# First latent layer: where x blocks 2 and 3 are loaded, turned and normed

## What was changed

Blocks 2 and 3 of x (tiles 8 to 15) are requested only once the fourth w_ada slice is in. Their transposes move on TensorE from between `pe_mod` 1, 2 and 3 to behind the z products of blocks 0 and 1; their copies, squares and norms follow on ScalarE and VectorE. The z products of blocks 1 and 2 are cut in two halves, with the sum of squares of the next block between them. The event that ends the load stage comes after the transposes of block 3.

```diff
         pe_mod(M, pe, 0, "all", 0, 4)
         pe_stats(M, pe, lay.tag, bufs, 0)
         pe_mod(M, pe, 1, "all", 0, 4)
-        pe_load_x(M, pe, lay, 2)
+        pe_stats(M, pe, lay.tag, bufs, 1)
         pe_mod(M, pe, 2, "all", 0, 4)
-        pe_stats(M, pe, lay.tag, bufs, 1)
-        pe_load_x(M, pe, lay, 3)
-        M.psum_full.here(("end", st))
         pe_mod(M, pe, 3, "all", 0, 4)
         pe_z(M, pe, lay, 0)
-        pe_stats(M, pe, lay.tag, bufs, 2)
-        pe_z(M, pe, lay, 1)
-        pe_stats(M, pe, lay.tag, bufs, 3)
-        pe_z(M, pe, lay, 2)
+        for b in (1, 2):
+            pe_load_x(M, pe, lay, b + 1)
+            pe_z(M, pe, lay, b, 0, 4)
+            pe_stats(M, pe, lay.tag, bufs, b + 1)
+            pe_z(M, pe, lay, b, 4, 4)
+        M.psum_full.here(("end", st))
         pe_z(M, pe, lay, 3)
...
         act_rstd(M, act, g, bufs, 0)
-        act_load_x(M, act, lay, 2)
         act_square(M, act, g, bufs, 1)
         act_rstd(M, act, g, bufs, 1)
-        act_load_x(M, act, lay, 3)
         act_scale(M, act, lay, bufs, 0)
-        act_square(M, act, g, bufs, 2)
         act_scale(M, act, lay, bufs, 1)
         act_gate(M, act, lay, 0)
-        act_rstd(M, act, g, bufs, 2)
-        act_square(M, act, g, bufs, 3)
-        act_scale(M, act, lay, bufs, 2)
-        act_gate(M, act, lay, 1)
-        act_rstd(M, act, g, bufs, 3)
-        act_scale(M, act, lay, bufs, 3)
-        act_gate(M, act, lay, 2)
+        for b in (1, 2):
+            act_load_x(M, act, lay, b + 1)
+            act_square(M, act, g, bufs, b + 1)
+            act_gate(M, act, lay, b, 0, 4)
+            act_rstd(M, act, g, bufs, b + 1)
+            act_scale(M, act, lay, bufs, b + 1)
+            act_gate(M, act, lay, b, 4, 4)
         act_gate(M, act, lay, 3)
...
     if lay.sample:
-        dve_mod(M, dve, 0)
-        dve_mod(M, dve, 1)
-        dve_load_x(M, dve, lay, 2)
-        dve_mod(M, dve, 2)
-        dve_load_x(M, dve, lay, 3)
-        dve_mod(M, dve, 3)
+        for i in range(4):
+            dve_mod(M, dve, i)
     stage_begins(M, dve, before)
     for b in range(lay.nblk):
+        if b >= 2:
+            dve_load_x(M, dve, lay, b)
         dve_norm(M, dve, lay, bufs, b)
...
     M.const_loaded.here("all")
-    sp_load_x(M, sp, first, M.xd[0], 4, first.ntile)
+    sp_load_x(M, sp, first, M.xd[0], 4, 8)
+    sp.wait_ge(M.w_loaded[1], M.w_loaded[1].at(("ada", 3)))
+    sp_load_x(M, sp, first, M.xd[0], 8, first.ntile)
```

## The program it belongs to

```python
def rms_norm(x, g):
    xf = x.astype(jnp.float32)
    y = xf * lax.rsqrt(jnp.mean(xf * xf, axis=-1, keepdims=True) + EPS)
    return (y * g.astype(jnp.float32)).astype(x.dtype)

mod_s = (jax.nn.silu(c) @ w_ada[l] + b_ada[l])[:, None, :]
sh_s, sc_s, g_s = jnp.split(mod_s, 3, axis=-1)
h = rms_norm(x, norm_g) * (1.0 + scale) + shift
proj = h @ w_in                       # its last 1024 columns are z
mix = jnp.concatenate([oa, ob, oc], axis=-1) * jax.nn.silu(z)
```

## The kernel as it stood

| | before |
|---|---|
| median of 3 runs | 3360.83 us |
| lowest run | 3354.79 us |
| profiled execution | 3363.38 us |
| its span, slowest core | 3361.8 us |
| TensorE busy | 3030.3 us, 90% |
| VectorE busy | 1628.7 us, 48% |
| ScalarE busy | 1999.4 us, 59% |
| TensorE share of the chain that ended last | 68% |
| DMA share of that chain | 7% |

### Its profile

One profiled execution on the slowest core, in us unless ns is written; L12 is line 12 of the kernel. 1 busy time (PEld: TensorE's weight loads), 2 busy tenths in 40 slices (PEclk: granted clock), 3 DMA queues, 4 the chain that ended last, 5 costly groups with the idle time before them and its releaser, 6 DMA issues.

```text
span 3361.8 us, 70523 instructions; the slowest of 8 cores (3349.5 to 3361.8 us)
## 1 busy us (share of the span) xinstructions
PE 3030.3 (90%) x26768; PEld 1780.0 (53%) x26768; DVE 1628.7 (48%) x4072; ACT 1999.4 (59%) x2668; POOL 329.3 (10%) x512
## 2 busy tenths in 40 slices
PE   3989999998999999999999999999996979888887
PEld 3545555545556554456556444555554635455463
DVE  2355554344555535355653525556353453535445
ACT  3537777652777775267779435777845544445353
POOL 0112000001300000130000013100000101010110
PEclk8989999999999999999999999999998989898998
DMA  9422224215221122411113240211024736365462
GB/s 205 60 31 25 25 25 50 42 26 75 33 25 24 21 34 40 70 24 25 18 23 52 40 68 3 22 13 16 14 63 124 104 63 85 62 79 92 47 110 66
DMA packets 285353, 169.82 MB, mean 51 GB/s; under 512 B 168544, under 2 KB 276320, under 8 KB 282976
## 3 DMA queue, kind: packets, MB, share of 16 engines
q0 software_dynamic: 228544, 99.11, 25.7%
q1 hardware_dynamic: 56480, 66.20, 6.3%
HBM read 230.81 MB, written 33.55 MB: 79 GB/s over the span
## 4 chain that ended last, share of the span: by engine, by line
PE 68%; DVE 10%; ACT 8%; DMA 7%; issue 5%; POOL 1%; SPq 1%; DVEq 0%; ACTq 0%; POOLq 0%
PE ps L562 29%; PE ps L932 16%; PE ps L819 10%; PE ps L895 10%; ACT arena L1033 7%; DVE arena L1387 4%; DMA ndv<-arena 2%; DVE arena L1400 2%; DMA wblk<-w_in 1%; DMA arena<-dfts 1%; DMA wblk<-w_ada 1%; ACT arena L1037 1%; DVE mixT L1387 1%; POOL arena L1907 1%; DVE xT L1395 1%
## 5 line engine op out<-in xcount | busy, mean ns | idle before, releaser
L1033 ACT ACTIVATE arena<-ps 128x1024 bf16<-128x1024 f32 (+2 forms) x1438 | 1360.4, 1019 | 378.0 <-PE ps L895 327.0
L932 PE MATMUL ps<-arena 128*128 128x129 bf16 (+1 forms) x11232 | 864.2, 219 | 56.2 <-DVE arena L1400 21.4
L932 PEld LDWEIGHTS ps<-arena 128*128 128x128 bf16 x11232 | 619.4, 98 | 392.0 <-issue 386.6
L895 PE MATMUL ps<-arena 64*128 64x512 bf16 (+3 forms) x3168 | 555.0, 365 | 57.1 <-ACT arena L1033 45.7
L1387 DVE TENSOR_TENSOR arena<-arena 128x512 f32<-128x512 bf16 (+2 forms) x594 | 409.6, 693 | 113.9 <-ACT arena L1033 36.9
L819 PE MATMUL ps<-hT,wblk 128*128 128x512 bf16 x1792 | 439.8, 386 | 8.9 <-DVE arena L1400 7.4
L1400 DVE COPY arena<-ps 128x387 f32<-128x387 f32 (+4 forms) x396 | 193.6, 527 | 468.3 <-PE ps L932 284.3
L562 PE MATMUL ps<-wblk,hT 128*128 128x128 bf16 (+1 forms) x4608 | 402.7, 245 | 12.0 <-DVE arena L1400 9.2
L562 PE MATMUL ps<-hT,wblk 128*128 128x512 bf16 x1536 | 346.8, 388 | 45.2 <-DVE hT L1486 37.3
L562 PEld LDWEIGHTS ps<-wblk,hT 128*128 128x128 bf16 x4608 | 346.3, 98 | 44.7 <-issue 16.5
L562 PE MATMUL ps<-mixT,wblk 128*128 128x512 bf16 x1536 | 346.4, 387 | 11.2 <-DVE mixT L1395 9.8
(11 more groups left out here) (86 smaller groups left out, 1878.1 us busy)
## 6 DMA issues: line engine op xcount, KB each, us to landing
wblk<-w_in POOLq DMA_DIRECT2D x112, 256.0 KB, 6.8
wblk<-w_ada POOLq DMA_DIRECT2D x24, 1024.0 KB, 10.7
wblk<-w_in POOLq DMA_DIRECT2D x16, 1024.0 KB, 9.7
arena<-dfts SPq DMA_DIRECT2D x16, 1024.0 KB, 9.1
wblk<-w_out POOLq DMA_DIRECT2D x16, 1024.0 KB, 9.6
arena<-xs SPq DMA_DIRECT2D x16, 512.0 KB, 9.3
ys<-arena SPq DMA_DIRECT2D x16, 512.0 KB, 6.1
ndk<-arena SPq DMA_DIRECT2D x64, 128.0 KB, 2.2
```

Source lines behind the costliest of these rows:

```text
L895: mm = pe.e.matmul(out=M.psum.ap[:, b0 + lane, col:col + n * 128], lhsT=KT[rows, j * 128:(j + 1) * 128], rhs=QT[rows, s.q0 + qt0 * 128:s.q ...
L932: mm = pe.e.matmul(out=acc, lhsT=et[:, lane, col + t * 128:col + (t + 1) * 128], rhs=vv, start=bank not in begun, stop=s.last, skip_group_ ...
L1033: return act.e.activation(**kw).then_inc(M.act_wrote.up(name), 1)
```

## A guess before measuring

The prediction had TensorE mostly waiting up to 84.5 us, with DMA engines at a share above 1, then TensorE as the limit. Its terms, -10 + 11.7 + 3.5 + 3 + 1 = +9 us, gave 3369 us, range 3356 to 3379 us.

## Measured

The kernel needs nearly the same time, 0.32% more.

| | before | after |
|---|---|---|
| median of 21 runs each | 3354.04 us | 3364.46 us |
| lowest run | 3346.09 us | 3357.94 us |
| span of the profiled execution, slowest core | 3361.8 us | 3360.6 us |
| TensorE busy | 3030.3 us | 3026.9 us |
| last 32 modulation products begin, mean of 8 cores | 73.1 us | 61.0 us |

The ratio after to before is 1.0032, with a 95% interval of 1.0021 to 1.0042: 10.7 us slower (3354.04 x 0.0032), between 7 and 14. The two profiled spans don't show it, since one execution differs from the next by as much.

What follows compares the result with a forecast made beforehand.

Steps and rivals of the forecast that it cites:

- Bounds: Start of the kernel: TensorE mostly waits up to 84.5 us, DMA at 263 to 272 GB/s; then TensorE sets pace for 60.62 us.
- The w_ada slice earlier: Load before the last modulation products: the slice (2 MB, 8 us) lands near 62 us instead of 72.2.
- The z products 10 us earlier: Start of the z products on TensorE: about 10 us earlier, near 74.5 us, counted as -10 us.
- What the early start came from: Load stage: the change takes 4 MB of x from in front of the slice, some 15 us of traffic at 270 GB/s.
- The transposes at +11.7 us: TensorE: two sets of 32 transposes, 5.86 us each, move from waiting time into the stretch where TensorE is the limit.
- The wait for the norm of block 3: TensorE before block 3's z products: 10.5 us of norm covered by 7 us of products, so about 3.5 us of waiting.
- The wait for PSUM banks: Around block 2: ScalarE gives back the second half's banks only after its norm work, another 3 us or so.
- The second half of the z weights: Weight load for the z products: may cost 1 us.
- Nothing behind takes it up: Behind the z products: the sum of +9 us stays whole, since the Fourier stage starts from TensorE's last z product.

## Review

### Why the prediction's time held, though some of its steps didn't

The main cause of the measured outcome: the change let the z products begin 6.8 us earlier and lengthened the TensorE-bound stretch from the first z product to the Fourier stage by 18.5 us, from 60.7 to 79.3. Of these 7 us are 64 transposes that used to lie in waiting time, and 11 us are two stops of TensorE with the lower clock behind them, since half a block of z products is too short to cover the norm of the next block. With the transposes left in the stretch but the norms covered by whole z blocks, the stretch fell by 11.3 us and the kernel came to 0.9994 (0.9978 to 1.0009) of the time before, while the change is at 1.0032 (1.0021 to 1.0042).

The prediction, 3369 us for a kernel then at 3360.83, was a sum of +9 us (its terms give 9.2, so 3370); measured were +10.7 us, between 7 and 14. That the two are so close is in part luck, since some of its terms were off and made up for each other:

- Bounds. The start was said to be bound by the DMA of the modulation slices, and the part from 84.5 us on by TensorE without a gap. That held. But TensorE wasn't idle through all of it: in the kernel before it was busy for 11.4 of the 15 us from 50 to 65 us. And of the DMA rates that the prediction gave for the stand of 22.06 us, 263 to 272 GB/s, the first was read behind it, at 75 to 80 us; from 50 to 60 us it was 193.
- The w_ada slice earlier: forecast for about 62 us; the products that wait for it began at 61.0 us in the mean of the cores. It was priced at 8 us for 2 MB; the profile counts 1024 KB for it, and on core 5 of the kernel after it took 9.8 us from issue to landing.
- The z products 10 us earlier: mis-sized, 6.8 us measured. The forecast had the z weights share the queues with late x, but gave this too little: hT of block 0 was written at about 72.7 us on the slowest core and TensorE began at 78.25 us. With x held until these weights were in, the z products began at 73.2 us (mean of the cores) instead of 77.8.
- What the early start came from: put down to x leaving from in front of the slice because it is requested late. This step failed for the half that the request alone decides, block 2. Most of that block was in before the slice was asked for: from 40 to 50 us the kernel before moved 231 GB/s. With x requested as before and only the order changed, the products that wait for the slice began at 62.8 us and the z products at 73.5 us, earlier still than in the change by 4.1 us (mean of four cores, one execution each); the request behind the slice left the DMA engines at a share of 0.57 from 40 to 50 us and cost time. The half that block 3 has in it held by another way: its load waits for the transposes of block 2, which the new order puts behind the z products.
- The transposes at +11.7 us: mis-sized, 7.0 us measured. The 5.86 us per 32 came from a stretch at a granted clock of 0.62; behind z products they run at 1.00 and take 3.5 us per 32.
- The wait for the norm of block 3, 3.5 us because half a block of z products covers it and not a whole one: measured 3.56 us on all cores.
- The wait for PSUM banks, 3 us because ScalarE's Silus come behind its norm work: measured 3.37 us on all cores in the transposes of block 3, with the cause as forecast.
- The second half of the z weights, 1 us: in the change nothing was seen of it.
- Left out: the lower clock behind each stop. Against full speed the 64 products of block 3 took 2.5 us more, and the transposes and 32 products behind the first stop 1.7 us more (means over the cores of the rows' lengths), 4.2 us in all. With the stop before block 3 taken away the stretch shrank by 6.8 us, nearly twice the stop.
- Nothing behind takes it up: that missed by 2.3 us. The Fourier stage began 11.7 us later, and at about 220 us 9.4 us of that were left; TensorE's stand for Fourier tables was 1.2 us shorter, and the products behind it faster (16 of them 3.61 us instead of 5.30 on core 0).

The overpriced transposes (4.7 us) and the forgotten clock (4.2 us) nearly cancelled, and so did the start gained too little (3.2 us) and the 2.3 us given back later with the 1 us for the second half of the z weights.

### What to carry to other kernels

When work moves from a DMA-bound part behind the start of a TensorE-bound part, count three things: the work itself at the speed it will have there, every wait whose cover it halves, and the slower clock behind each wait. Cover a norm of 10.5 us by a whole block of 13.98 us and not by half a block, and look where the banks are given back in the evacuating engine's list. Before a load is held back, look at what the DMA engines do in that time: here they had 10 us at a share of 0.57, and the load that would have filled them came to stand beside the weights that were needed next. A change of order can take a load away from a full queue by itself, where the load waits for buffers that the reordered work frees.

### What the runs showed of the hardware

- A short stop of TensorE can cost half to four fifths of its length again. Behind 3.56 us of standing the clock on the slowest core was 0.50 for the next 4.2 us, and the 64 products took 15.7 to 16.8 us on the eight cores, instead of 13.98.
- It isn't the same each time. Behind the stop of 3.37 us, cores 2 and 3 ran the next 32 products in 6.85 and 7.07 us, the other six in 7.7 to 8.2 us, though all had stood equally long. With x held until the z weights were in, one core of eight stood 3.56 us and ran the 64 products behind it in 13.97 us, at no cost.
- The 128x128 f32 transposes took 3.5 us per 32, 109 ns each, at a granted clock of 1.00, behind z products. In the kernel before, core 4 ran its 32 of block 2 at 0.62 in 5.7 us, starts counted, and core 7 at 1.00 in 3.7 us: the same list of instructions, priced by the clock that each core happened to have.
